# Rotary operands of an attention's scores padded with zero rows from 64 to 128

### What does this kernel compute?

```python
q_nope = rmsnorm(q[..., :NOPE_DIM], mla_qn_norm)                  # 128 wide
q_pe = rope_2d(rmsnorm(q[..., NOPE_DIM:], mla_qr_norm), tabs)     # 64 wide
...
k_pe = rope_2d(rmsnorm(k_pe, mla_kr_norm), tabs)
q_mla = jnp.concatenate([q_nope, q_pe], axis=-1)
k_mla = jnp.concatenate([k_nope, jnp.broadcast_to(k_pe[:, :, None, :], (B, S, MLA_HEADS, ROPE_DIM))], axis=-1)
out_mla = dense_bidirectional_attention(q_mla, k_mla, v_mla)      # softmax(q k^T * scale) v
```

### What was edited?

The tiles of the transposed rotary key and queries get 128 partitions in place of 64. GpSimd writes zeros to the upper 64 rows: of the key early, of the queries once the input activations that lie in the same memory are used up. TensorE waits for both memsets ahead of the second attention. The transposes still write the lower 64 rows, and the score product reads all 128.

```diff
-    kpeT = at("k_peT", [ROPE, 512], R0 + 28 * KB)
+    kpeT = at("k_peT", [P, 512], R0 + 28 * KB)
...
-    qpeT = at("q_peT", [ROPE, HEADS, 512], X0 + 48 * KB)
+    qpeT = at("q_peT", [P, HEADS, 512], X0 + 48 * KB)
...
+        rope_padded = sem("rope_padded")
...
-                ch["turns"] = [turn(1, False, [lambda t, s=stg: s[:, t, 0:ROPE]], [kpeT[:, :]], None, ROPE)]
+                ch["turns"] = [turn(1, False, [lambda t, s=stg: s[:, t, 0:ROPE]], [kpeT[0:ROPE, :]], None, ROPE)]
...
-                                    [qpeT[:, 4 * i + b, :] for b in range(4)], None, ROPE) for i in range(2)]
+                                    [qpeT[0:ROPE, 4 * i + b, :] for b in range(4)], None, ROPE) for i in range(2)]
...
+            rope_q = next(c for c, ch in enumerate(chunks) if ch.get("rope") == 0)
+            pool.memset(kpeT[ROPE:P, :], 0.0).then_inc(rope_padded, 1)
+            pool.wait_ge(acc_done, NT * rope_q)
+            pool.memset(qpeT[ROPE:P, :, :], 0.0).then_inc(rope_padded, 1)
...
                     do_turn(mix_turns[0])
+                    pe.wait_ge(rope_padded, 2)
                     attend(NU, lambda h: [qnT[:, h], qpeT[:, h]], lambda h: [knT[:, h], kpeT], v_mla, q["c"])
```

### What does the profiler show before the change?

The page is one execution under the profiler, slowest core; times in us unless marked ns, Lnnn a source line. Parts: engine busy times, 40 slices in busy tenths (PEclk is TensorE's granted clock), DMA queues, the critical chain, the costliest instruction groups (busy, mean ns, idle before and its releaser), DMA issues.

```text
span 1768.4 us, 18647 instructions
## 1 busy us (share of the span) xinstructions
PE 1659.4 (94%) x7790; PEld 919.3 (52%) x7790; DVE 495.1 (28%) x728; ACT 353.0 (20%) x552; POOL 23.5 (1%) x23
## 2 busy tenths in 40 slices
PE   8999999999999999989999898898998998988987
PEld 7888887788876787863333232332332232222322
DVE  3433325544873432331011021120120110111202
ACT  5422224523454432220000000000000000000000
POOL 1100000000000000000100000000000000000000
PEclk9999999999999999999999999999999999999999
DMA  8433331233210443188999999999999999999997
GB/s 295 117 96 95 107 95 48 84 84 95 75 45 1 171 173 108 48 322 319 410 409 409 409 410 410 410 410 410 409 410 410 409 410 410 410 410 410 409 409 284
DMA packets 162406, 479.78 MB, mean 271 GB/s; under 512 B 20112, under 2 KB 32528, under 8 KB 162352
## 3 DMA queue, kind: packets, MB, share of 16 engines
q1 hardware_dynamic: 161280, 476.23, 70.2%
q0 software_dynamic: 1072, 2.77, 0.7%
HBM read 473.85 MB, written 6.03 MB: 271 GB/s over the span
## 4 chain that ended last, share of the span: by engine, by line
PE 73%; DMA 18%; SPq 4%; DVE 3%; ACT 1%; issue 1%; DVEq 0%; ACTq 0%
PE ps L1458 16%; PE ps L1245 11%; PE ps L1247 11%; PE ps L1246 11%; DMA ring<-w_up 8%; DMA ring<-w_gate 8%; PE ps L1430 7%; PE ps L1443 6%; SPq L546 4%; PE ps L1311 2%; PE ps L1293 2%; PE ps L1408 2%; DMA ring<-w_down 1%; PE ps L1333 1%; PE ps L1321 1%
## 5 line engine op out<-in xcount | busy, mean ns | idle before, releaser
L1458 PE MATMUL ps<-ring,xeT 128*64 128x512 f32 x1968 | 445.4, 597 | 61.2 <-DMA ring<-w_up 40.0
L1458 PEld LDWEIGHTS ps<-ring,xeT 128*64 128x64 f32 x1968 | 133.9, 137 | 364.2 <-issue 267.7
L1443 PE MATMUL ps<-ring,hidT 128*64 128x512 f32 x1008 | 221.5, 594 | 6.3 <-DMA ring<-w_down 5.6
L1245 PE MATMUL ps<-w_hi,actT_hi 128*128 128x512 f32 x512 | 200.3, 391 | 1.7 <-DVE w_lo L901 1.4
L1247 PE MATMUL ps<-w_hi,actT_lo 128*128 128x512 f32 x512 | 199.4, 389 | 0.0
L1246 PE MATMUL ps<-w_lo,actT_hi 128*128 128x512 f32 x512 | 199.2, 389 | 0.0
L901 DVE TENSOR_TENSOR w_lo<-w_raw,w_hi 128x2048 fp32r<-128x2048 f32 (+1 forms) x56 | 126.2, 2254 | 213.6 <-ACT w_hi L692 213.6
L1157 DVE TENSOR_TENSOR y<-y,ps 128x1024 f32<-128x1024 f32 x64 | 78.2, 1221 | 371.8 <-PE ps L1430 371.8
L1443 PEld LDWEIGHTS ps<-ring,hidT 128*64 128x64 f32 x1008 | 70.3, 137 | 146.6 <-issue 131.9
L692 ACT ACTIVATE w_hi<-w_raw 128x2048 fp32r<-128x2048 f32 (+1 forms) x57 | 106.5, 1868 | 196.3 <-PE ps L1247 192.2
L855 ACT ACTIVATE hid<-ps 128x512 f32<-128x512 f32 x16 | 9.6, 597 | 596.2 <-PE ps L1458 596.2
(11 more groups left out here) (213 smaller groups left out, 1451.0 us busy)
## 6 DMA issues: line engine op xcount, KB each, us to landing
ring<-w_gate SPq DMA_DIRECT2D x63, 2048.0 KB, 22.9
ring<-w_down SPq DMA_DIRECT2D x63, 2048.0 KB, 23.8
ring<-w_up SPq DMA_DIRECT2D x60, 2048.0 KB, 23.5
w_raw<-w_in SPq DMA_DIRECT2D x31, 1024.0 KB, 5.3
w_raw<-w_out SPq DMA_DIRECT2D x16, 1024.0 KB, 5.1
extra<-w_up SPq DMA_DIRECT2D x4, 2048.0 KB, 13.8
w_raw<-w_kv_up SPq DMA_DIRECT2D x16, 256.0 KB, 3.9
w_raw<-w_q_up SPq DMA_DIRECT2D x12, 256.0 KB, 4.2
```

The costliest lines, as they stand in the source:

```text
L1245: pe.matmul(out, a_hi, hi[:, k, :], start=kk == 0, stop=False)
L1443: mm = pe.matmul(ps[64 * n:64 * n + 64, 2 + h, :], hidT[:, k, 64 * a:64 * a + 64], w[:, k, 512 * n:512 * n + 512], start=a == 0 and k == 0 ...
L1458: mm = pe.matmul(ps[64 * half:64 * half + 64, m // 4, :], xeT[:, b, c, 64 * n:64 * n + 64], w[:, c, 512 * half:512 * half + 512], start=m ...
```

### How long did it take before?

| what | number |
|---|---|
| time, median of 3 (lowest to highest) | 1770.5 us (1769.29 to 1770.71) |
| span of the profiled execution | 1768.4 us |
| TensorE products (PE), busy | 1659.4 us, 94% |
| TensorE weight loads (PEld), busy | 919.3 us, 52% |
| VectorE (DVE), ScalarE (ACT), GpSimd (POOL), busy | 495.1, 353.0, 23.5 us |
| GpSimd copy of 128x2048 fp32 (line 678), mean of 4 | 1896 ns |
| granted TensorE clock, 522 to 580 us | 1.00 of full speed |

### What happened to the run time?

Faster: a run takes 0.62% less time than it did.

The changed kernel took 1759.04 us (1756.83 to 1760.09) against 1770.4 us (1769.29 to 1770.71): a ratio of 0.9938, 95% interval 0.9926 to 0.9951, or 11.4 us saved. (The 1770.5 us of the table before was the median of three launches; a fourth is counted here.)

A forecast was written before the change was run, and what follows sets the result against it. TensorE was taken to set the time in the second attention; 16 units save 9.3 to 11.7 us, less up to half a microsecond each for first units and zeroing, giving 1760.0 us, range 1757.6 to 1763.0.

The forecast's parts named there:

- 1.74 us, was forecast for the 8 records: Second attention: 8 score records, all 128 rows high, take 8 x 0.2175 = 1.74 us in place of 2.32, 0.58 less.
- 0.58 to 0.73 us a unit: Second attention: saving from shorter score records, plus transposes falling from 0.59 towards 0.44 us; 9.3 to 11.7 us for 16.
- half a microsecond for the first units: Start of second attention: first units may give back half a microsecond while they wait for the first exponentials.
- the zeroing, if that slowed VectorE: GpSimd memsets before the scores: 64x4096 takes about 4 us; up to half a microsecond off if busy VectorE slows.
- The gain reaches the end: Experts from 800 us: DMA full, but weights start as TensorE frees buffers, so the stretch moves forward whole.
- 9.3 to 11.7: Second attention: the forecast saving in us over 16 units, at 0.58 to 0.73 us a unit.

### Why was the prediction right?

**The main cause: four changes of operand height in every unit of the second attention, each of which held up the weight load behind it.** The forecast of 1760.0 us (1757.6 to 1763.0) held: 1759.04 us was measured, 11.4 us less than before. A unit fell from 3.80 to 3.06 us on the chain of waits; 0.74 us over four changes is 0.185 us a change, close to the 184 to 190 ns that one weight load takes. Before, the loads behind a change stood idle for about 0.33 us each. For the 50 loads of score products among them no other engine released them. For the transposes' loads behind a rotary product the profile names ScalarE's exponentials in 12 cases, but that wait went too when the order of the products alone was changed, with the exponentials as they were.

With equal heights the loads run beside the products in flight. First the rotary pair of one unit before (load, then product), then in the changed kernel:

```profile
538.22 0.29 PEld L1311 LDWEIGHTS ps<-k_peT,q_peT 64*128 64x128 f32 x2 [0.33 <-issue]
538.23 0.70 PE L1311 MATMUL ps<-k_peT,q_peT 64*128 64x256 f32 x2
```

```profile
540.37 0.41 PEld L1317 LDWEIGHTS ps<-k_peT,q_peT 128*128 128x128 f32 x2
540.58 0.59 PE L1317 MATMUL ps<-k_peT,q_peT 128*128 128x256 f32 x2
```

Behind a change the load began 0.01 us ahead of its product, in the changed kernel 0.21 us ahead. That the price of a change is one load that nothing hides is read from this and from the sizes; how much of it is the load and how much a wait for the products before it is not shown, since the ends of products are modelled.

Six kernels, the one before among them, put the attention's length in order by the number of changes (from the first load of its scores to the first load of the output projection):

| score products | changes in a unit | a unit, us | the attention, us | saved, timed, us |
|---|---|---|---|---|
| 128, 64, 128, 64 rows (before) | 4 | 3.80 | 585.5 - 522.1 = 63.4 | |
| the same, zero rows written but not read | 4 | 3.79 | 585.6 - 522.2 = 63.4 | -0.6 |
| 128, 64, 64, 128 rows | 2 | 3.45 | 579.8 - 521.9 = 57.9 | 5.7 |
| 64, 64, 64, 64 rows (half the plain dimensions left out) | 2 | 3.40 | 578.7 - 522.5 = 56.2 | 7.1 |
| 128, 96, 128, 96 rows | 0 | 3.07 | 574.6 - 522.8 = 51.8 | 10.2 |
| 128 rows throughout (the change) | 0 | 3.06 | 573.8 - 522.2 = 51.6 | 11.4 |

The 11.4 us are against 1770.4 us of the kernel before, the others against its 1769.21 us beside them, and -0.6 is within the spread. The scores run two units ahead of the transposes, so those of the first three units come one behind the other, and the whole attention has 64, 64, 32, 28, 0 and 0 changes in the order of the table; that is part of why the two kernels with two changes in a unit differ.

**A narrow product is not dear in itself.** With all score products cut to 64 rows the kernel took 1762.13 us, and inside the scores the pairs of records started 0.43 us apart as at 128 rows. With the order alone changed, so that two rotary products stand together, half of the gain came back (1763.5 us) without a zero written. The Trainium skill agrees: the page "TensorE: Matmul & The Clock Gate", in the table under "Why this matters for your kernels", says that a lone product of 32 rows takes the time of one of 128. No run here times 32 rows; the pairs of 64 rows, 0.43 us apart like those of 128, fit it.

**The size of the saving was read from a place that already ran without changes.** The first attention has the same score products on 128 rows only; its 4 records took 0.87 us, and twice that, 1.74 us, was forecast for the 8 records of the second, which took 1.73. Its transposes took 0.44 us behind such products, and 0.44 is what they came to here. So 0.58 to 0.73 us a unit was the right term, and its upper end came true. The Trainium skill, page "TensorEngine Tiling (Array Packing)", section "Key Properties", says that a change of the tiling mode drains TensorE. The trace agrees in that a change between 64 and 128 rows cost 0.17 to 0.20 us here; it has no record of a mode, so that the height of the operands sets one is not shown. The Trainium skill, on that page in the section "Available Configurations", lists settings of 128, 64 and 32 rows. That 96 rows cost nothing beside 128 (a unit of 3.07 us) fits if they take the setting of 128; no run shows which they take.

**What the forecast set against the saving did not come.** It allowed half a microsecond for the first units, which might wait for the first exponentials, and up to as much for the zeroing, if that slowed VectorE. The first 24 score records took 5.18 us (522.46 to 527.64 us) and the transposes began right behind them. Before, they had taken 7.33:

```profile
522.35 7.33 PE ps L1311 x24
```

The zeroing of the queries' upper rows, estimated at 4 us, took 3.51, at 426.5 us, nearly 96 us before the scores. The forecast had taken VectorE's load beside it from 440 to 475 us (28.98 of 35 us busy); where the zeroing really ran, 425 to 440 us, VectorE was busy for 11.69 of 15 us. The product on VectorE beside it took 2.29 us with and without it, and the scores began at 522.46 us in place of 522.35. With the zeros written but not read the kernel took 1769.76 us against 1769.21, a ratio of 1.0002 (0.9992 to 1.0011). The forecast does not say how much it took off: its saving of 10.5 us is also the middle of 9.3 to 11.7. The 0.96 us between forecast and measurement are less than the 3.3 us between the fastest and the slowest launch of the changed kernel, so they are given no cause.

**The gain reaches the end, as forecast.** The output projection began 11.7 us earlier (573.8 in place of 585.5 us) and the first gather of the experts 11.6 us earlier (782.9 in place of 794.5). In the experts the DMA engines are full in both, at 401 GB/s over equal stretches of 968 us, but the queue that fetches the weights waits for TensorE's products to be done with a buffer (in the kernel before 86 times, for 288.6 us, on one line of the experts' products alone), so the stretch moved whole:

```profile
SPq L546 <- PE ps L1458: 288.6, 86, 20.9
```

### What carries over to other kernels?

Look for weight loads that stand idle with no engine to release them, and check whether the operands' heights alternate there between 64 rows and more. The idle loads alone are no sign: those of the experts' products, all 128 rows high, stood idle 879 times for 279 us in both kernels. The same kind of product elsewhere in the kernel, between equals, tells what it would take without. Here the zero rows cost nothing in the product (379 ns a record, as the plain ones), and a memset on an idle engine long before cost nothing that could be measured (1.0002, 0.9992 to 1.0011). Where padding is not to be had, putting products of the same height next to each other saved half here, 5.7 us. Count the changes, not the narrow products: each was worth about 0.185 us here, where TensorE was the engine that set the pace.

### What did the runs show of the hardware that was not expected?

Padding to 96 rows is as good as to 128 (1758.98 and 1759.04 us; 51.8 and 51.6 us for the attention). The zeroing on GpSimd took the same time for half the partitions, 3506 ns for 32x4096 and 3512 ns for 64x4096. A change is not dear to exactly the same degree everywhere: 0.17 us at the two borders of scores that are all 64 rows high, 0.175 (half of 3.80 - 3.45) for the two of the four changes that the order took away, 0.195 (half of 3.45 - 3.06) for the two that it left, 0.185 on the mean of all four.

In the first gather of the experts the same 32 records took 5.34 us in one profiled execution, at a granted clock of 0.66 of full speed, which lies between the levels of 1.2 and 2.4 GHz, and 3.64 us in another, at 1.00, the 2.4 GHz level. Ahead of it TensorE waited for VectorE in both. Where the gather was slow, TensorE had been busy for 2.55 and 2.68 of 4 us in the two stretches before it, at 0.81 and 0.77. Where it was fast, the clock had fallen earlier, to 0.63 with TensorE busy for 2.31 of 4 us, and was back at 0.94 in the 4 us before the gather. Two profiles can differ by 1.7 us for that alone.
